# A hybrid encoder layer on eight cores: start-up loads reordered, w_out cast ahead in DRAM, and the pooling mixer's work re-timed

## What was changed

It has four parts. (1) The x tiles get a fourth buffer, and x and g_mix are loaded ahead of the small parameters; what VectorE and ScalarE do with these moves two tiles later. (2) The key cache of head 0 is requested during the third and fourth of GpSimd's tiles and not after the last; the broadcast of the bias rows of heads 2 to 7 and w_pool are requested with the queries of heads 1 and 4. (3) Three quarters of w_out are cast to bf16 into a DRAM tensor, in four pieces, issued with the queries of heads 2 to 5, and the third stage loads column blocks 1 to 3 from it. (4) In heads 6 and 7 a block's window sums stand right behind its projection; the state rows and the subtraction stand behind the next block's projection, and the products with w_pool between the projection pieces of a later block.

```diff
+def _mixer(i):
+    j = BLOCKS[i]
+    out = [(("um", j, 0, 0), 4096), (("um", j, 0, 1), 4096), (("um", j, 1, 0), 4096), (("um", j, 1, 1), 4096), (("um", j, 2, 1), 4096)]
+    if i % 2 == 1 and i >= 3:
+        uo = _result(BLOCKS[i - 3] // 2)
+        out = [x for pair in zip(out, uo) for x in pair] + uo[5:]
+    return out + (_close(BLOCKS[i - 1]) if i else []) + [(("pl", j, st), 0) for st in range(j // 2 + 1)]
+def _result(g):
+    return [(("uo", g, dc, t), 1024 if t < 2 else 256) for dc in range(2) for t in range(3)]
+def _close(j):
+    return [(("us", j), 500), (("pm", j), 0)]
...
-    late = _mixer(MIX[6])[1] if h == 7 else []
-    main, own = _mixer(MIX[h])
+    for j in MIX[h]:
+        rest += _mixer(TURN[j])
     if h == 7:
-        own += [(("pad",), 6000)] + [(("uo", 0, dc, t), 500) for dc in range(2) for t in range(3)]
-        return main[:5] + late + main[5:] + own
-    return rest + late + main
+        rest += [(("pad",), 4000)] + _close(LAST) + [(("pad",), 4000)] + _result(0)
+    return rest
...
-        if i in (0, 1, 2, 3, 4, 5, 9, 13) and turns:
+        if (i < 8 if h == 7 else i in (0, 1, 2, 3, 4, 5, 9, 13)) and turns:
...
+    wo16 = nc.dram_tensor("wo16", [D, 1536], BF16, kind="Internal")
-    NXS = 3
+    NXS = 4
...
             pool.wait_ge(s_cast, CASTS[2 * x + 2])
+            if x in (2, 3):
+                cache_k(0, x - 2)
...
         for s in range(2):
-            cache_k(0, s)
             cache_v(0, s)
-        pool.dma_start(out=rscr.ap()[2:8], ...).then_inc(d_rscr2, 16)
-        pool.dma_start(out=wp[:], ...).then_inc(d_wp, 16)
...
         def wo_issue(cb):
-            pool.dma_start(out=wo[cb][:], in_=w_out_v[:, :, cb * 512:(cb + 1) * 512]).then_inc(d_wo[cb], 16)
+            src = wo16_v[:, :, (cb - 1) * 512:cb * 512] if cb else w_out_v[:, :, 0:512]
+            pool.dma_start(out=wo[cb][:], in_=src).then_inc(d_wo[cb], 16)
...
                 if kind == "q" and lab[2:] == (0, 0):
+                    if lab[1] == 1:
+                        pool.dma_start(out=rscr.ap()[2:8], ...).then_inc(d_rscr2, 16)
+                    elif lab[1] == 4:
+                        pool.dma_start(out=wp[:], ...).then_inc(d_wp, 16)
+                    if 2 <= lab[1] < 6:
+                        r = 512 * (lab[1] - 2)
+                        pool.dma_start(out=wo16.ap()[r:r + 512, :], in_=w_out.ap()[r:r + 512, 512:2048]).then_inc(d_wc, 16)
...
-        x_load(1)
         sp.dma_start(out=gbc[:], in_=gmix.ap().partition_broadcast(128)).then_inc(d_g, 16)
-        x_load(2)
+        for n in range(1, NXS):
+            x_load(n)
+        (the five loads of small parameters, which stood ahead of x_load(1))
```

More of the change, by code:

```diff
@@ L315, in build_program @@
     kv23 = sb("kv23", [128, 2, 4608], BF16)
-    norm_base = at[0] - 9216
+    norm_base = at[0] - 18432
     at[0] = norm_base
@@ L320, in build_program @@
     wv2 = sb("wv2", [128, 16, 256], BF16)
-    xs.append(sb("xs2", [128, D], F32))
+    xs += [sb(f"xs{i}", [128, D], F32) for i in (2, 3)]
     xb = [sb(f"xb{i}", [128, D], BF16) for i in range(2)]
@@ L335, in build_program @@
     assert at[0] <= 123 * K
-    at[0] = norm_base + 9216
+    at[0] = norm_base + 18432
     PT = [sb(f"pt{i}", [128, 1024], BF16) for i in range(4)]
@@ L420, in build_program @@
     s_fsq, s_fb, s_frt, s_frs, s_y = sem("fin_squared"), sem("fin_mean"), sem("fin_rms"), sem("fin_rstd"), sem("y_ready")
-    d_y, d_gH = sem("d_y"), sem("d_gH")
+    d_y, d_gH, d_wc = sem("d_y"), sem("d_gH"), sem("d_w_out_cast")
     use, gone = {}, {}
@@ L556, in pe_program @@
                 x_turned(n)
-            if n == 1:
+            if n == 3:
                 tables()
@@ L799, in pe_program @@
                     group_out(lab)
-                elif lab[0] not in ("rs", "ob", "pl"):
+                elif lab[0] not in ("rs", "ob", "pl", "pm"):
                     project(lab)
@@ L895, in act_program @@
     def act_program():
-        act.wait_ge(s_lam1, 1)
-        act.activation(out=lamt[:, 2:4], in_=lamt[:, 0:2], func=AF.Exp).then_inc(s_lam2, 1)
         act.wait_ge(s_cdve, 1)
@@ L941, in act_program @@
                 evac_xt(n - 1)
+            if n == 2:
+                act.wait_ge(s_lam1, 1)
+                act.activation(out=lamt[:, 2:4], in_=lamt[:, 0:2], func=AF.Exp).then_inc(s_lam2, 1)
             if n >= 3:
@@ L1106, in dve_program @@
         dve.memset(cols[:, C_SEPS:C_SEPS + 1], SUBLN_EPS).then_inc(s_cdve, 1)
[L1107 to L1120, removed]
         dve.memset(st_tm[:], 0.0).then_inc(s_st0, 1)
         dve.memset(kv01[:, :, 2192:4532].rearrange("p a (t d) -> p a t d", d=130)[:, :, :, 128:129], 1.0)
-        dve.memset(values_of(2)[:, :, 128:129], 1.0)
         def tables_out():
@@ L1139, in tables_out, with tables_in @@
             dve.tensor_copy(out=stateT[:, 1, :, :], in_=st[:, :, 32:48]).then_inc(free[b], 1)
+        def tables_in():
+            dve.wait_ge(d_par, 48)
+            dve.tensor_tensor(out=lamv[:, 0, :], in0=lamv[:, 0, :], in1=lamv[:, 1, :], op=ALU.mult)
+            mark(dve.tensor_tensor(out=lamv[:, 2, :], in0=lamv[:, 2, :], in1=lamv[:, 3, :], op=ALU.mult))
+            dve.reduce_sum(out=lamt[:, 0:1], in_=lamv[:, 0, :], axis=AX.X)
+            dve.reduce_sum(out=lamt[:, 1:2], in_=lamv[:, 2, :], axis=AX.X).then_inc(s_lam1, 1)
+            dve.wait_ge(s_lam2, 1)
+            mark(dve.tensor_tensor(out=lamt[:, 4:5], in0=lamt[:, 3:4], in1=lamt[:, 2:3], op=ALU.subtract))
+            dve.tensor_scalar(out=cols[:, C_NEGLAM:C_NEGLAM + 1], in0=lamt[:, 4:5], scalar1=-LAMBDA_INIT, scalar2=None, op0=ALU.add)
+            dve.tensor_scalar(out=g_sb[:], in0=g_sb[:], scalar1=1.0 - LAMBDA_INIT, scalar2=None, op0=ALU.mult)
+            dve.memset(tab[32:33, :], NEG)
+            mark(dve.memset(zer[:], 0.0))
+            dve.wait_ge(d_oh, 32)
+            dve.tensor_scalar(out=ohc[:, 0, :], in0=zer[:], scalar1=oh[:, OH_FAR:OH_FAR + 1], scalar2=None, op0=ALU.add)
+            dve.tensor_scalar(out=ohc[:, 1, :], in0=zer[:], scalar1=oh[:, OH_FB:OH_FB + 1], scalar2=None, op0=ALU.add).then_inc(s_oh, 1)
         dve.wait_ge(d_g, 16)
@@ L1179, in dve_program @@
             if n == 2:
+                tables_in()
+            if n == 4:
                 tables_out()
@@ L1292, in cache_out @@
             dve.tensor_copy(out=kcT[s][:, g3 * 1024:g3 * 1024 + n], in_=bkb(b)[:, 0:n]).then_inc(free[b], 1)
+        dve.memset(values_of(2)[:, :, 128:129], 1.0)
         dve.memset(values_of(3)[:, :, 128:129], 1.0)
@@ L1321, in dve_program @@
                     state_out(lab[1])
-                elif kind == "pl" and lab[2] == lab[1] // 2 + 1:
+                elif kind == "pm":
                     pooled(lab[1])
@@ L1433, in w_issue, with cache_k, cache_v @@
             pool.dma_start(out=wsl[i % NW][:], in_=wsrc[i]).then_inc(d_w[i % NW], 16)
+        def cache_k(h, s):
+            if h < 8:
+                pool.dma_start(out=ktm[s][:, 0:16, :], in_=ck.ap()[s, 0:2048, h, :].rearrange("(t p) d -> p t d", p=128)).then_inc(d_k[s], 16)
+                pool.dma_start(out=ktm[s][0:16, 16, :], in_=ck.ap()[s, 2048:2064, h, :]).then_inc(d_k[s], 16)
+        def cache_v(h, s):
+            if h < 8:
+                pool.dma_start(out=vc[s][:, 0:16, 0:128], in_=cv.ap()[s, 0:2048, h, :].rearrange("(t p) d -> p t d", p=128)).then_inc(d_v[s], 16)
+                pool.dma_start(out=vc[s][0:16, 16, 0:128], in_=cv.ap()[s, 2048:2064, h, :]).then_inc(d_v[s], 16)
         for x, n in enumerate(STORED):
@@ L1465, in pool_program @@
         pool.wait_ge(s_vones, 2)
[L1467 to L1475, removed]
         for s in range(2):
-            cache_k(0, s)
             cache_v(0, s)
-        pool.dma_start(out=rscr.ap()[2:8], in_=bass.AP(r8d, 2 * LTOT, [[LTOT, 6], [0, 128], [1, LTOT]])).then_inc(d_rscr2, 16)
-        pool.dma_start(out=wp[:], in_=w_pool.ap().rearrange("g (cc p) d -> p g cc d", p=128)).then_inc(d_wp, 16)
         def masked(g):
@@ L1508, in pool_program @@
         w_out_v = w_out.ap().rearrange("(c p) n -> p c n", p=128)
+        wo16_v = wo16.ap().rearrange("(c p) n -> p c n", p=128)
         def wo_issue(cb):
-            pool.dma_start(out=wo[cb][:], in_=w_out_v[:, :, cb * 512:(cb + 1) * 512]).then_inc(d_wo[cb], 16)
+            src = wo16_v[:, :, (cb - 1) * 512:cb * 512] if cb else w_out_v[:, :, 0:512]
+            pool.dma_start(out=wo[cb][:], in_=src).then_inc(d_wo[cb], 16)
         def summed(j, st):
@@ L1531, in pool_program @@
                 kind = lab[0]
-                if kind == "pl" and lab[2] <= lab[1] // 2:
+                if kind == "pl":
                     summed(lab[1], lab[2])
                 if kind == "q" and lab[2:] == (0, 0):
+                    if lab[1] == 1:
+                        pool.dma_start(out=rscr.ap()[2:8], in_=bass.AP(r8d, 2 * LTOT, [[LTOT, 6], [0, 128], [1, LTOT]])).then_inc(d_rscr2, 16)
+                    elif lab[1] == 4:
```

(15 more changed lines are left out.)

## The program it belongs to

```python
def reference(x_prompt, x_sample, cache_k, cache_v, state_pool, meta, ...):
    # h = [16 meta rows | 2048 frames] x 4 streams, and 64 new frames x 16 running streams; D = 2048
    u, q, k, v = split(rmsnorm(h, g_mix) @ w_in)            # 1024 columns each, 8 heads of 128
    means over the last 2, 4, 8, 16 rows of u (four groups of 256 channels), minus u
    a = einsum(means - u, w_pool) * pool_scale               # mixer A
    a_map = softmax(q_m k_m^T / 8 + rel_bias, block-causal)  # m = 0, 1: two maps per head
    o = (a_map[0] - lam * a_map[1]) @ v                      # mixer B, over cache and new rows
    b = rmsnorm(o, g_subln) * (1 - lambda_init)
    h = h + concat(a, b) @ w_out                             # [.., 2048] x [2048, 2048]
    n = rmsnorm(h, g_ffn)
    h = h + (silu(n @ w_gate) * (n @ w_up)) @ w_down         # D_FF = 5632
    y = rmsnorm(h, g_final)
    # outputs: y, the new k and v rows, the last 15 rows of u of each stream
```

## Baseline

| what | value |
|---|---|
| time of the 3 runs | 2049.24, 2229.29, 2237.71 us |
| the profiled execution, its time | 2049.85 us |
| its span on the slowest core, and on all | 2048.8 us; 2023.4 to 2048.8 us |
| busy share: TensorE, its weight loads | 91%, 52% |
| busy share: VectorE, ScalarE, GpSimd | 36%, 23%, 12% |
| chain that ended last: PE, DMA, DVE, issue, ACT, POOL | 79%, 7%, 5%, 4%, 3%, 2% |
| DMA issued by GpSimd: data, share of the 16 engines | 114.07 MB, 44.7% |
| DMA issued by SyncE: data, share | 51.26 MB, 7.6% |

### One profiled run, no edit

One profiled execution on the slowest core, in us unless ns is written; L12 is line 12 of the kernel. 1 busy time (PEld: TensorE's weight loads), 2 busy tenths in 40 slices (PEclk: granted clock), 3 DMA queues, 4 the chain that ended last, 5 costly groups with the idle time before them and its releaser, 6 DMA issues.

```text
span 2048.8 us, 37650 instructions; the slowest of 8 cores (2023.4 to 2048.8 us)
## 1 busy us (share of the span) xinstructions
PE 1860.5 (91%) x14704; PEld 1069.0 (52%) x14704; DVE 734.8 (36%) x1478; ACT 473.5 (23%) x752; POOL 242.1 (12%) x265
## 2 busy tenths in 40 slices
PE   2985999999999788699989999999999999999995
PEld 1763767766775444244445444454545454444542
DVE  3632344334433243135102332415151523324158
ACT  2642444444444444022100000000000000000004
POOL 1031111112112641100100000000000000000000
PEclk9998999999999899899999999999999999999998
DMA  8569376556646452950776264453453553635204
GB/s 193 191 127 127 52 83 73 61 73 70 71 64 67 43 74 76 229 68 1 120 107 82 42 83 68 57 83 56 69 83 42 83 70 54 83 56 68 42 1 185
DMA packets 264627, 167.74 MB, mean 82 GB/s; under 512 B 130769, under 2 KB 253361, under 8 KB 259576
## 3 DMA queue, kind: packets, MB, share of 16 engines
q0 software_dynamic: 237056, 114.07, 44.7%
q1 hardware_dynamic: 27400, 51.26, 7.6%
HBM read 257.89 MB, written 21.45 MB: 136 GB/s over the span
## 4 chain that ended last, share of the span: by engine, by line
PE 79%; DMA 7%; DVE 5%; issue 4%; ACT 3%; POOL 2%; DVEq 0%; ACTq 0%; POOLq 0%; SPq 0%
PE score L865 16%; PE score L868 16%; PE bank L884 16%; PE bank L613 6%; PE bank L626 3%; PE score L839 3%; PE bank L741 3%; PE bank L839 2%; DMA wv<-w_in 2%; PE bank L597 2%; DMA wgu<-w_up 2%; PE score L699 2%; POOL ut L1526 1%; PE bank L768 1%; DMA ktm<-ck 1%
## 5 line engine op out<-in xcount | busy, mean ns | idle before, releaser
L865 PE MATMUL score<-abT,wgu 128*128 128x512 bf16 (+1 forms) x2112 | 368.8, 328 | 15.6 <-DMA wgu<-w_up 9.7
L868 PE MATMUL score<-abT,wgu 128*128 128x512 bf16 (+1 forms) x2112 | 364.7, 326 | 0.0
L884 PE MATMUL bank<-wd,actT 128*128 128x512 bf16 x1584 | 344.3, 379 | 11.2 <-DVE hres L1401 7.3
L1377 DVE TENSOR_TENSOR actT<-score,sgt 128x512 bf16<-128x512 f32 x132 | 73.7, 558 | 632.5 <-ACT sgt L1067 632.5
L1401 DVE TENSOR_TENSOR hres<-bank,hres 128x512 f32<-128x512 f32 x396 | 271.7, 691 | 69.4 <-PE bank L884 68.8
L865 PEld LDWEIGHTS score<-abT,wgu 128*128 128x128 bf16 x2112 | 179.2, 98 | 191.4 <-issue 22.1
L1067 ACT ACTIVATE sgt<-score 128x512 f32<-128x512 f32 x132 | 64.7, 490 | 916.7 <-PE score L868 916.7
L868 PEld LDWEIGHTS score<-abT,wgu 128*128 128x128 bf16 x2112 | 178.9, 98 | 166.1
L884 PEld LDWEIGHTS bank<-wd,actT 128*128 128x128 bf16 x1584 | 153.9, 98 | 198.4 <-issue 15.0
L981 ACT ACTIVATE pt<-score,cols 128x1024 bf16<-128x1024 f32 x128 | 141.9, 1113 | 202.0 <-PE score L699 105.4
L1567 POOL DMA_DIRECT2D wgu<-w_gate x22 | 25.2, 1147 | 746.8 <-PE score L868 592.9
(11 more groups left out here) (252 smaller groups left out, 1697.3 us busy)
## 6 DMA issues: line engine op xcount, KB each, us to landing
wgu<-w_gate POOLq DMA_DIRECT2D x22, 1024.0 KB, 9.6
wgu<-w_up POOLq DMA_DIRECT2D x22, 1024.0 KB, 13.7
wd<-w_down POOLq DMA_DIRECT2D x11, 2048.0 KB, 12.8
xs<-xin SPq DMA_DIRECT2D x17, 1024.0 KB, 6.2
w<-w_in POOLq DMA_DIRECT2D x28, 512.0 KB, 8.0
y<-hres SPq DMA_DIRECT2D x9, 1024.0 KB, 3.9
ktm<-ck POOLq DMA_DIRECT2D x16, 512.0 KB, 5.9
vc<-cv POOLq DMA_DIRECT2D x16, 512.0 KB, 9.0
```

Source lines behind the costliest of these rows:

```text
L865: mm = pe.matmul(bkf(bA)[:, 0:n], lhsT=wgu[pair % 2][:, c, 0, sub * 128:(sub + 1) * 128], rhs=n2T[:, c, c0:c0 + n], start=(c == 0), stop=( ...
L868: mm = pe.matmul(bkf(bB)[:, 0:n], lhsT=wgu[pair % 2][:, c, 1, sub * 128:(sub + 1) * 128], rhs=n2T[:, c, c0:c0 + n], start=(c == 0), stop=( ...
L884: mm = pe.matmul(bkf(b), lhsT=actT[g % 2][:, i, tt * 128:(tt + 1) * 128], rhs=wd[g % 2][:, i, cb * 512:(cb + 1) * 512], start=(i == 0), st ...
L1377: dve.tensor_tensor(out=actT[g % 2][:, i, c0:c0 + n], in0=bkf(b)[:, 0:n], in1=sgt[k[0] % 2][:, 0:n], op=ALU.mult).then_inc(free[b], 1)
```

## A guess before measuring

Untouched dense matmuls fill the time after 1000 us; gains lie in three earlier TensorE gaps. 10 + 24 - 3 + 18 + 11 = 60 us off 2049 gives 1989, stated as 1992 us; 8 times in 10 between 1965 and 2026 us.

## Measured

The edit saved 1.1% of the run time.

The changed kernel took 0.9894 of the time of the kernel before, 95% interval 0.9873 to 0.9914: some 22 us less on 2049 us, where 57 us less were forecast and the range ended at 2026 us (1.1% less). Its median over 20 runs, with the disturbed ones, was 2028.38 us.

What follows compares the result with a forecast made beforehand.

Steps and rivals of the forecast that it cites:

- The mixer, counted 18 us: Mixer A: most of an 11.2 us bank wait and a 9.3 us exponential wait goes, plus a little clock; 18 us.
- The little that was hoped of the clock: Mixer A, 750 to 800 us at clock 0.90: denser work wins a little, included in the 18 us.
- The key cache, counted 24 us less 3: Start-up, 150 to 200 us: head 0's cache, requested some 70 us earlier, saves 24 us; sharing DMA with x may cost 3.
- The x tiles, counted 10 us: Start-up: a fourth buffer gives x one more tile of lead against a 15.32 us wait; 10 us.
- The cast of w_out in DRAM, counted 11 us: Output projection: half the bytes to read halve the transfer of w_out's second block, waited for 24.47 us in the chain; 11 us.
- The rival that the prediction named: Six heads: casts, bias broadcast and early cache delay w_in slices on GpSimd's queue, some 8 us each, leaving about 2040 us.

## Review

### Why the prediction was wrong

The direction was right and the size was not: 57 us less were forecast (2049 to 1992 us) and some 22 us came (ratio 0.9894, 95% interval 0.9873 to 0.9914), outside the range. **The main cause of the measured gain is the new order of the pooling mixer: alone on the kernel before it gave a ratio of 0.9929 (0.9911 to 0.9946), 14.5 us. The early request of head 0's key cache gave 0.9970 (0.9957 to 0.9984), 6 us. The two together gave 0.9898, the whole change 0.9894, so the four x buffers, the reordered start and the cast of w_out in DRAM add nothing that can be measured.**

**The mixer, counted 18 us, was right in kind and 3.5 us too large.** It was to remove most of two waits and win a little of the clock. The old order put the window sums of two blocks one behind the other on GpSimd, eight additions from 670 to 693 us in the chain, and a value matmul then waited 9.3 us for an exponential. The prediction took the exponential to stand behind a projection's buffer on ScalarE; the chain shows another link: the exponential waited 10.8 us for a bias addition on VectorE, which stood behind the block's subtraction, and that waited for the sums. With the additions right behind each projection that wait is gone, and so is the 5.1 us wait for a bank. Waits of 4.3, 2.3 and 3.5 us for ScalarE took their place. From head 5's scores over the cache to the output projection the time fell from 212.4 to 198.9 us (medians over the cores). The little that was hoped of the clock came too: between 750 and 800 us it was 0.90 before and after, but over the whole of that stretch it stood at its lower level for 37.4 us before and 23.9 us with the new order, and TensorE was busy for 3.0 us less with the same matmuls.

**The key cache, counted 24 us less 3, was the step that failed by most: it gave 6 us.** It counted what stood between 150 and 200 us on the slowest core, a transfer of 24.66 us in the chain and some 20 us of idle TensorE, as if all of it ended with the transfer; TensorE's wait for the key cache was 16.4 us of it. On the other cores TensorE waited 3.0 to 10.7 us in all, and the metric is the slowest of all eight, which need not be the same core without that wait. Then the next wait was uncovered: head 0's first exponential needs the bias tile, and that 8 KB transfer took 15.99 us to land beside GpSimd's cache loads, so TensorE stood up to 11.3 us for it with only the key cache moved (one core of eight; 0 to 7.6 us on the others). The Trainium skill, page "DMA: Bandwidth & Descriptors", section "Queues, rings and completion order", says that a DMA engine takes turns between the queues it has work for, a packet at a time. By that a small transfer on another queue waits for its turns and not for the whole of the large ones; the trace shows only that it is slow beside them. Stalls in head 0 that the profile puts down to nothing stayed as well (2.3 to 8.8 us on seven of eight cores after the change). The packets of the instruction queue say what they are: each of them ends 1.2 to 1.6 us after a block of 16 KB on that queue has landed, so TensorE had run out of instructions, beside the same loads.

**The x tiles, counted 10 us, gave nothing.** One more buffer was to give one more tile of lead, about 10 us, out of a row of 15.32 us in the chain. But 10.5 us is the distance from one pair of tiles to the next when nothing is late, so one tile is half of that, and the late tile cost only part of the row: the last pair's first squaring came 10.2 us after the tile before it in the kernel before (core 3), and 3.8 us after it in the changed one. The first query projection still began at 140.7 us, against 141.0 us before, so the 6 us that lie between these two distances were lost again elsewhere in the first stage. Part of the loss is the clock: the tables now stand behind the wait for w_in's value columns, and on four cores of eight the granted clock stayed at its lower level, 0.50, until 60.6 to 62.9 us, where the others left it at about 52 us. Those four began the projection at 142.6 to 144.7 us, the others at 137.5 to 138.7 us. With the tables put back all eight left the lower level by 55.9 us and began by 139.3 us, but the kernel as a whole was not faster (ratio 0.9916, 0.9894 to 0.9937). The fourth buffer was not run by itself.

**The cast of w_out in DRAM, counted 11 us, gave about nothing.** The prediction halved the transfer because it halved the bytes read. The wait for the second block fell only from 11.8 to 17.4 us (by core) to 7.4 to 11.6 us, with the first block still cast from f32 and 9 MB of residual rows loaded at the same time; which of the two holds it up no run shows. The output projection became 5 us shorter (154.3 us without the cast, 149.3 us with it). The casts themselves load the DMA engines in heads 1 to 4, which were called idle: the prediction did not look at what ran beside them. With them TensorE stalled once near 320 us, 2.2 to 3.9 us on six cores of eight, and so it did on three of eight in each of the two other kernels that issue them; on the 40 cores of the five kernels without them nothing there reached 2 us. Head 2 took 78.4 us against 75.1 us without the casts, but 74.9 and 75.6 us in those two others, so this is no fixed cost. The changed kernel without the cast took the same time (ratio 0.9898, 0.9877 to 0.9919).

**The rival that the prediction named, a wait of 8 us in each of six heads for w_in slices queued behind the casts, did not come.** No core of the changed kernel shows such waits; the only ones of that size are in head 0 of the kernel before, 6.7 to 10.0 us on four cores. The stages of heads 3, 4 and 5 are 74.4, 74.0 and 74.1 us before and 74.4, 74.0 and 74.0 us after.

What stays open: what the casts cost in time (with the copy written and not read the ratio was 0.9908, 0.9882 to 0.9933, which allows the 3 us of the stall and does not show them), and why the SwiGLU's first stage was 145.1 us in the changed kernel and 136.5 to 143.0 us in the seven others; each is one profiled execution.

### What to carry to other kernels

Before a wait is counted as a gain, ask what would have ended the idle time next, and read it on every core: a wait behind a wait takes over, and the slowest core's wait is not the others'. What was counted on waits that repeat on all cores with the same length (9.3 and 5.1 us here, set by an order of instructions) came in by four fifths (14.5 of 18 us), while what was counted on those for transfers, which differed by core from 3 to 17 us, came in by a quarter or not at all. Work moved into "idle" DMA time should be charged with what runs beside it, the loading of instructions included, and moving small work behind a long wait can cost the clock as well. Before a stage's median is read as a gain, compare two kernels whose code is the same up to there: here they differed by up to 8 us.

### What the runs showed of the hardware

- In one execution cores 2 and 3 had a granted clock of 0.81 for 132 us and again for 26 us, between the two usual levels, and 16 matmuls of 512 columns took 4.20 us instead of 3.45 us (0.82). The Trainium skill, page "TensorE: Matmul & The Clock Gate", Part 1, describes a limiter with a ratio of 13/16 (0.8125) that takes a whole die. The ratio agrees; here only two cores of the die showed it, and cores 0 and 1 ran at 1.00 in the same stretch. The row of core 2, then of core 4:

```profile
850.00:900.00 50.00, 50.00 (x233) 22.78 (x232) 18.29 (x22) 16.81 (x20) 0.00 (x0) 0.81 0.00 1
```

```profile
850.00:900.00 50.00, 50.00 (x304) 25.61 (x303) 25.97 (x30) 18.67 (x23) 0.00 (x0) 1.00 0.00 1
```

- TensorE can stall with nothing that the profile names as its releaser ("issue"), and here these stalls are, as far as traces can tell, waits for its own instructions. The eight traces of eight cores hold 63 of them of 1.6 to 9.3 us after the first 135 us, all before 340 us. Every one ends 1.1 to 1.6 us after a packet of 16 KB on the instruction queue has landed; in one of them the packet had started only 6.8 us after TensorE had stopped. Of the 688 waits of TensorE of over 1.5 us between 135 and 1000 us that have a named releaser, 4 end so. Core 1 of the changed kernel stands still from 173.7 to 182.5 us (first row). Its DMA queues from 173.8 to 179.9 us, and then to 182.5 us (packets, MB, share of the engines), show the block come late, with the engines nearly full of other work:

```profile
182.50 0.40 PE L741 MATMUL bank<-kv,pt 128*128 128x129 bf16 x2 [8.79 <-issue]
```

```profile
q0 software_dynamic: 1794, 0.53, 96.5%
q1 hardware_dynamic: 369, 0.18, 13.9%
```

```profile
q0 software_dynamic: 753, 0.22, 81.3%
q1 hardware_dynamic: 123, 0.06, 11.6%
q8 instruction: 1, 0.02, 2.2%
```

A full share alone does not bring the stall: from 320 to 330 us core 1 was busy for 6.11 us at a DMA share of 1.03 in the changed kernel, and for 9.04 us at 1.08 with the mixer alone changed. Why the block starts late on one core and not on another is open.
- A PEclk of 1.00 ahead of a core's first record of the clock says nothing. In all 64 core traces the first record is a rise to 1.00, at 25.3 to 55.0 us. Where matmuls of 256 columns ran before it their median was 417 to 421 ns, as at a recorded 0.50, and at a recorded 1.00 it was 272 to 273 ns.
